# Where ScalarE takes the first picks' exponents in the expert stage of an eight-core kernel

## What was changed

Two edits. In `order`, the step `find_keys` of head 0 comes ahead of `lay_out` 2 instead of behind it, and `tables` of head 0 ahead of `lay_out` 3 instead of behind it (`scores` of head 1 and `keep_tables` of head 0 follow with one lay_out fewer ahead of them). And ScalarE does a one-column Exp right behind its two copies into `xq`, in place on a column that is no longer read; its result is not used.

```diff
@@ stage_d, the order of steps
     order = [("job", 0), ("evac", 0), ("turn", 0), ("turned", 0), ("scores", 0),
              ("job", 1), ("evac", 1), ("turn", 1), ("turned", 1), ("lay_out", 0), ("lay_out", 1), ("first_8", 0), ("next_8", 0),
-             ("best_pairs", 0), ("lay_out", 2), ("find_keys", 0), ("lay_out", 3), ("tables", 0), ("lay_out", 4), ("scores", 1),
-             ("keep_tables", 0)]
-    order += [("lay_out", g) for g in range(5, GROUPS)]
+             ("best_pairs", 0), ("find_keys", 0), ("lay_out", 2), ("tables", 0), ("lay_out", 3), ("scores", 1), ("keep_tables", 0)]
+    order += [("lay_out", g) for g in range(4, GROUPS)]
@@ stage_d, ScalarE
             for f in range(2):
                 act.wait_ge(S["x2_turned"], f + 1)
                 nc.scalar.activation(by_bank(W["xq"], f), turned(aux[0], f), ACT.Copy).then_inc(S["x2_hi"], 1)
+
+            nc.scalar.activation(S["n2_ss"][rows, 5:6], S["n2_ss"][rows, 5:6], ACT.Exp).then_inc(S["n2_root"], 1)
             act.wait_ge(S["n2_x"], 2)
             nc.scalar.activation(W["x2_hi_rows"][rows, :], W["x2"][rows, :], ACT.Copy).then_inc(S["x2_hi"], 1)
```

## The computation

```python
q = (xb @ w_q).reshape(T, HEADS, 2, 128)
s = einsum('thpd,hpnd->thpn', q, sub_keys)           # 2 x 128 key scores
sv, si = top_k(s, 16)
cand = sv[..., 0, :, None] + sv[..., 1, None, :]     # 256 pairs
cidx = si[..., 0, :, None] * 128 + si[..., 1, None, :]
top_s, top_pos = top_k(cand, 16)
idx = take_along_axis(cidx, top_pos)
g = softmax(top_s)
act = gelu(einsum('thkd,td->thk', expert_u[idx], xb))
y = einsum('thk,thkd->td', g * act, expert_v[idx])
```

## Where the time went without the edit

| what | value |
|---|---|
| median of 3 runs | 619.7 us (619.47 to 653.89) |
| the profiled execution | 618.6 us |
| its span, slowest core | 616.8 us (cores: 610.3 to 616.8) |
| PE / DVE / ACT / POOL busy | 84% / 58% / 41% / 22% |
| DMA | 144.68 MB, mean 235 GB/s |
| mean granted TensorE clock, by core | 0.949 to 0.967 |

### Its profile

One profiled execution on the slowest core, in us unless ns is written; L12 is line 12 of the kernel. 1 busy time (PEld: TensorE's weight loads), 2 busy tenths in 40 slices (PEclk: granted clock), 3 DMA queues, 4 the chain that ended last, 5 costly groups with the idle time before them and its releaser, 6 DMA issues. The chain is left out here.

```text
span 616.8 us, 8323 instructions; the slowest of 8 cores (610.3 to 616.8 us)
## 1 busy us (share of the span) xinstructions
PE 515.6 (84%) x3074; PEld 369.7 (60%) x3074; DVE 356.8 (58%) x757; ACT 250.4 (41%) x501; POOL 138.5 (22%) x131
## 2 busy tenths in 40 slices
PE   0999999999999998579988778998886866666765
PEld 0999999888999867568888645453232312121211
DVE  2944498253563305487766543858585767768443
ACT  2624648253441214476893536523231313133111
POOL 1701101611100000600024303242433423233320
PEclk9999999999999999989998975799998999999899
DMA  8930555452942243975587795999999999999994
GB/s 212 318 132 18 172 171 168 119 146 100 251 147 40 74 126 100 310 259 209 173 284 244 267 286 191 337 323 341 338 343 344 317 340 345 341 340 343 326 342 149
DMA packets 24460, 144.68 MB, mean 235 GB/s; under 512 B 4476, under 2 KB 5292, under 8 KB 8164
## 3 DMA queue, kind: packets, MB, share of 16 engines
q0 software_dynamic: 11440, 78.31, 37.9%
q1 hardware_dynamic: 12404, 64.27, 33.3%
q10 hardware_dynamic: 576, 1.58, 0.7%
HBM read 140.60 MB, written 1.44 MB: 230 GB/s over the span
## 5 line engine op out<-in xcount | busy, mean ns | idle before, releaser
L1852 PE MATMUL bank<-d_uv,d_act 128*72 128x512 f32 x288 | 139.5, 614 | 44.5 <-ACT d_act L1659 44.5
L1783 DVE SCALAR_TENSOR_TENSOR d_uv<-d_uv,d_xl 128x1024 f32<-128x1024 f32 x72 | 88.0, 1222 | 77.0 <-DMA d_uv<-in_uv,d_expert 77.0
L241 DVE TENSOR_TENSOR w_lo<-all_w_all_raw,w_hi 128x1024 fp32r<-128x1024 f32 x70 | 88.3, 1306 | 62.3 <-ACT w_hi L231 62.2
L1597 POOL DMA_INDIRECT d_uv<-in_uv,d_expert x72 | 76.1, 1057 | 172.7 <-PE bank L1852 107.0
L1852 PEld LDWEIGHTS bank<-d_uv,d_act 128*72 128x72 f32 x288 | 37.4, 145 | 129.1 <-ACT d_act L1659 81.5
L231 ACT ACTIVATE w_hi<-all_w_all_raw 128x1024 fp32r<-128x1024 f32 x76 | 75.9, 1050 | 21.7 <-DMA all_w_all_raw<-in_w_all 13.2
L272 PE MATMUL bank<-w_hi,gla_x_hi 128*128 128x256 f32 x256 | 73.6, 287 | 0.0
L1649 ACT ACTIVATE d_gelu<-d_dot 128x1 f32<-128x1 f32 x72 | 14.6, 203 | 144.7 <-DVE d_uv L1783 144.4
L274 PE MATMUL bank<-w_hi,gla_x_lo 128*128 128x256 f32 x256 | 72.4, 283 | 0.0
L273 PE MATMUL bank<-w_lo,gla_x_hi 128*128 128x256 f32 x256 | 72.4, 283 | 0.0
L272 PE MATMUL bank<-gla_x_hi,w_hi 128*128 128x256 f32 x192 | 57.0, 297 | 14.6 <-DVE gla_x_lo L767 14.6
(11 more groups left out here) (300 smaller groups left out, 885.0 us busy)
## 6 DMA issues: line engine op xcount, KB each, us to landing
all_w_all_raw<-in_w_all SPq DMA_DIRECT2D x46, 1024.0 KB, 7.3
d_w_raw_d<-in_w_all SPq DMA_DIRECT2D x5, 1024.0 KB, 15.0
all_scratch<-mix_kT SPq DMA_DIRECT2D x32, 64.0 KB, 2.0
all_scratch<-k_scales POOLq DMA_DIRECT2D x16, 128.0 KB, 10.9
a_const_a<-in_const_a SPq DMA_DIRECT2D x1, 1369.5 KB, 21.0
d_uv<-in_uv,d_expert POOLq DMA_INDIRECT x72, 13.3
mix_kT<-in_xT ACTq DMA_DIRECT2D x2, 512.0 KB, 14.9
mix_kT<-in_xT SPq DMA_DIRECT2D x2, 512.0 KB, 12.4
```

Source lines behind the costliest of these rows:

```text
L241: engine.tensor_tensor(S["w_lo"][slot][:, c], S["w_raw"][buf][:, c], S["w_hi"][slot][:, c].bitcast(F32), ALU.subtract).then_inc(S[RESTS_AT ...
L1597: pool.indirect_dma_start(out=W["uv"][:, e % SLOTS, :], out_offset=None, in_=A["uv"], in_offset=bass.IndirectOffsetOnAxis(ap=W["expert"][: ...
L1783: nc.vector.scalar_tensor_tensor(out=W["uv"][:, e % SLOTS, 0:D], in0=W["uv"][:, e % SLOTS, 0:D], scalar=1.0, in1=W["xl"][:, g, :], op0=ALU ...
L1852: ins = nc.tensor.matmul(y_bank[rows, f, :], at, W["uv"][:, e % SLOTS, D + f * 512:D + (f + 1) * 512], start=e == 0, stop=e == items - 1)
```

## Timing with the edit

About level: a run takes 0.24% less time than it did.

The changed kernel takes 618.64 us (median of 20 runs, 616.89 to 621.28) against 620.33 us for the kernel before in the same series (20 runs); the ratio is 0.9976, 95% interval [0.9966, 0.9986]: about 1.5 us less, 0.9 to 2.1. A later series on another chip gave 0.9992 [0.9983, 1.0001], 0.5 us less. The ratios leave out four runs of the kernel before of 649 us and more, taken for a slower state of the chip.

A forecast was written before the change was run, and what follows sets the result against it. From the first gather on, DMA transfers were taken to bound the kernel; the first gather goes out 2.5 us earlier and nearly all reaches the end: 619.7 - 2.4 = 617.3 us. Predicted 617.4 us, between 615.9 and 619.4.

The forecast's parts named there:

- a queue that runs dry: Rival at the DMA queue ahead of the seventh gather: only 0.5 us of gain left, 619.2 us; no separate chance given.
- The end follows the moment at which the gathers begin, as long as the queue never runs dry.: DMA engines bound the kernel from the first gather on; nearly all of its 2.5 us lead should reach the end.
- ScalarE finds the table loaded; the exponents are out at 373.2, the first gather goes out at 376.9.: ScalarE, free at 372.89 us, needs 0.32 us for the exponents; first gather near 376.9 instead of 379.39 us.
- The last lay_out and with it the first products and the seventh gather gain some 0.5 us.: Seventh gather waits for first products, these for the last lay_out; only some 0.5 us of TensorE's idle time goes.
- About 3 us of work are queued at the seventh gather, and with 2 us of it gone the queue still doesn't run dry.: At the seventh gather's issue, 397.49 us, roughly 5 of 6.3 MB are moved; the remaining queue survives losing 2 us.
- second table load: Rival on ScalarE: the table is still loaded at the exponents, 1.28 us on the path, about 621 us; no separate chance given.

## Review

### Why the gain was there, but smaller than forecast

**The outcome and its cause.** The forecast was 617.4 us, a gain of about 2.4 us. The change gained 1.5 us of 620.3 (ratio 0.9976, interval 0.9966 to 0.9986) and took 618.64 us; in a second series, on another chip, it gained 0.5 us. It sends the first expert gather out 2.6 us earlier on core 0 (2.35 us in the mean of the cores), but the DMA engines then run out of work some 20 us later, ahead of the seventh gather: their busy share from 34 to 37 us after the first query copy (ScalarE's copy of the first queries, from which all times are counted here) fell from 0.95 to 0.59 in the mean of the cores. In the measured time there was some luck: 618.64 us lies within the range given, 615.9 to 619.4, but so does the 619.2 us that was named for a queue that runs dry, and it did run dry. Summed over the stretches up to 31 us the DMA engines work 2.3 us more than before, and from 31 to 56 us 1.8 us less.

**"The end follows the moment at which the gathers begin, as long as the queue never runs dry."** As a rule with its condition this held; the condition is what wasn't met. Two more gather slots, and the next head's tables laid out earlier, kept the queue from running dry in the old and in the new kernel. Between those two the change gained 1.8 us by the mean of the cores' spans (standard error 0.26), against 0.67 (0.19) without them on the same chip, and led by 0.79 MB of bytes moved after 56 us instead of by 0.21. At 338 GB/s 0.79 MB are 2.3 us, the whole lead of the first gather. The other way round, with the first gather of the changed kernel held back by 1.9 us, the share was back at 0.99 and the ratio was 0.9982, between the changed kernel's 0.9976 and 0.9992: a lead beyond what the queue can bridge was worth nothing that shows. That something else, such as the load on HBM, also takes a part isn't excluded by the times: 1.8 us is short of 2.3, at the edge of what its error allows.

**"ScalarE finds the table loaded; the exponents are out at 373.2, the first gather goes out at 376.9."** Right. With both timelines laid on the same first query copy, the first gather went out at 376.79 us. The one-column Exp took 1.28 us for the load and 0.20 for itself, while TensorE did the first query job, and delayed nothing: ScalarE still waited 3.77 us behind it. The Trainium skill, "ScalarE: Activation LUTs", section "Table sets: the hidden batching unit", says that copies are in every set, so that they don't undo such a load; the trace agrees, since the copies between the early Exp and the exponents caused no load.

**"The last lay_out and with it the first products and the seventh gather gain some 0.5 us."** The first part was right (the last lay_out was kept 0.62 us earlier on core 0), the rest wasn't: the seventh gather gained 0.09 us. Between them stands the third query job on TensorE, which ran 5.02 us before and 5.56 after (core 0). On core 0 the granted clock of TensorE fell to 0.50, the 1.2 GHz level, at about the third lay_out, after TensorE had waited for ScalarE several times, 0.3 to 0.5 us each. It comes back to 1.00, 2.4 GHz, within this job, in the mean of the cores 29.2 us behind the first query copy before and 29.4 after (mean granted clock of the cores from 28 to 31 us 0.81 before, 0.77 after; 1.00 from 31 us on). Whoever starts the job earlier does more of it at the low clock: with the early load alone the last lay_out was kept 1.3 us earlier than before (mean of the cores) and the job grew from 5.17 to 5.84 us, so that 0.65 us reached the first products. The Trainium skill, "TensorE: Matmul & The Clock Gate", section "What's actually happening", names the same two levels and activity as what switches them.

**"About 3 us of work are queued at the seventh gather, and with 2 us of it gone the queue still doesn't run dry."** This is the step that failed. The bytes were about right (2.4 us of work instead of 3, in the mean of the cores); the moment against which they were held was wrong: the seventh gather was counted from its issue, not from its first bytes. Those come about 2 us later. On core 0 of the changed kernel the seventh gather was issued at 394.90 us, the DMA engines were through with the first six at 395.53 and stood idle until 396.91; the first was issued at 374.29 and nothing moved until 376.04. At 34 us after the first query copy 6.07 of the 6.29 MB of the first six gathers had been moved (mean of the cores), so 0.65 us of work was left to bridge about 2 us. In the kernel before, 5.48 MB had been moved, 2.4 us of work were left, and the busy share stayed at 0.95. There, too, the two cores that were furthest ahead, with 6.1 and 6.2 MB moved, fell to 0.80 and 0.74. So the kernel before had just enough queued work, and most of the lead that the change gave was beyond it.

**The rivals named.** No second table load appeared, and no time was added. The case of a queue that runs dry, with only the seventh gather's 0.5 us left, had the mechanism right. Its 0.5 us agree with the second series (0.5) and with the bytes moved after 56 us (0.6 us), but not for its reason, as the seventh gather itself gained only 0.09 us; the first series measured more, 0.9 to 2.1 us. Why the two series differ stays open.

**Which part does it.** Loading the table early, in the old order, sent the first gather out only 1.3 us earlier, but it also brought the last lay_out forward by 1.3 us, against 0.4 with the whole change (mean of the cores), since TensorE's wait for the tables shrank with it. No gap opened ahead of the seventh gather (share 0.97). By mean spans this took 1.33 us off the kernel before (standard error 0.26), against 0.67 (0.19) for the whole change on the same chip, and 0.40 (0.17) for the new order alone on the other. So the new order isn't shown to add anything to the early load, and with both the mean span was 0.66 us (0.28) longer than with the early load alone. The ratios of the slowest cores, 0.9991, 0.9992 and 0.999, can't tell them apart; the first of them is raised by one run of 625 us, and the medians there are 617.15 against 618.48 us.

### What to carry to other kernels

A stream of transfers that starts earlier gains only as much as the queue can bridge until the next transfer that waits for a computed result; list those gates in order (here the seventh, which needs a free slot, and the tenth, which needs new indices) and ask of each whether it moves too. Count the queued bytes against the moment at which the gated transfer's first bytes flow, not its issue; here some 2 us lay between them. A table load can be moved into a wait by a one-column call of the same function; here only copies came between it and the exponents, and none caused a load.

### What the runs showed of the hardware

- A table load cost less than I had expected. The Trainium skill, "ScalarE: Activation LUTs", section "What ACT_TABLE_LOAD costs", gives about 1.28 us for the load and about 1.38 us more of draining, 2.66 us per switch. Here the load took 1.28 us, and it started 0.02 us behind the instruction ahead of it; with it moved away the exponents of the kernel in the old order were out 1.33 us earlier (mean of the cores), and in the new order 1.43 us earlier. The measurement decides: a switch cost 1.3 to 1.4 us on this path.
- Six indirect gathers of 1 MB are issued 1.25 us apart and take some 19 us to move at 338 GB/s, so the queue is filled once and then lives on its slots. Where the queue was empty, the first bytes moved 1.75 us (first gather) and 2.0 us (seventh) after the issue on core 0 of the changed kernel, and 2.7 us after it (first gather) on core 0 of the kernel before.
- TensorE's return to the 2.4 GHz level didn't move with the work ahead of it: in the kernel before, the changed kernel and the one with the early load alone the third query job began 26.1, 25.7 and 24.8 us after the first query copy, the full clock was back at 29.2, 29.4 and 29.2 us, and the job took 5.17, 5.46 and 5.84 us. It isn't always so: on two cores of the kernel before with 8 slots it came back only at 32.3 and 32.5 us, and the job took 6.6 and 6.7 us.
